# A hybrid decoder trunk: two layer norms applied after the up projections they feed, and the conv stage's weight remainders moved to GpSimd

## The edit

Two parts.

**Conv stage.** POOL makes the weight remainders of w_in from the second chunk of pair 1 on, and those of w_out's first pair. DVE does 28 taps (16 of the last tile) and no such remainders; ACT makes 3 products (15 for the last tile), POOL adds these 3 to DVE's sum. `u_seg` has two copies.

**Norms 1 and 3.** The up projection of the first half (up00, up10) multiplies the centred but unscaled stream times the gain, split into `xh`, `xl` tile by tile during the residual; two more columns hold gain and bias, so its matmuls have 322 columns. After each group DVE scales the accumulator by 1/deviation and adds the mean's and the bias's share (`normalized`), and ACT writes the gate to `gate_f`. POOL normalises one tile of `xr` for each up pair, three operations of 128x320; during down00 and down10 ACT and DVE split the normalised stream into `xh`, `xl` again, for up01 and up11. PE closes the sums between the first two chunks of the up projection.

```diff
-POOL_TAPS = 12
+POOL_TAPS = 3
...
+            def lo_part(p, ip, par_, j):
+                slot, n = 2 * par_ + j, p.kt * P
+
+                pool.wait_ge(hi_ready, splits(p, ip, par_, j))
+                pool.tensor_tensor(w_lo[:, slot, 0:n], w_raw[:, slot, 0:n], w_hi[:, slot, 0:n], ALU.subtract
+                                   ).then_inc(lo_ready, 1)
...
+            for i in range(KD):
+                lo_next(i, 0, 1)
+                lo_next(i, 1, 0)
+                if i:
+                    add_products(i - 1)
...
+                lo_next(i, 1, 1)
+                if i + 1 < KD:
+                    lo_next(i + 1, 0, 0)
...
+            def normalize(l):
+
+                pool.wait_ge(neg_mean_ready, l + 1)
+                pool.wait_ge(z_ready, KD * (l + 1))
+                for k in range(KD):
+                    pool.wait_ge(h_ready, KF * l + k + 1)
...
+                        pe.wait_ge(columns_ready, 2 * l + 2)
+                        project_chunk(up, 0, 0, 0, xh, xl, (z_ready, KD * l), T + 2)
+                        close_moments(before, 2 * l + 1)
+                        project_chunk(up, 0, 0, 1, xh, xl, (z_ready, KD * l), T + 2)
+                        project_group(up, 0, 1, xh, xl, cols=T + 2)
+                        project_pairs(up, xh, xl, cols=T + 2)
...
+            def scale_hi(l, k):
+
+                act.activation(xh[:, k, 0:T], xr[:, k, :], ACT.Identity, scale=par("mix_g")[:, k + KD * l, :]
+                               ).then_inc(z_hi_ready, 1)
...
+            for i in range(KD - 1):
+                taps(i, 0, EARLY_TAPS)
+                if i == 2:
+                    add_shift(1)
+                gate(i + 1)
+                taps(i, EARLY_TAPS, DVE_TAPS)
+                join(i)
...
+                        def normalized(par_, done):
+
+                            dve.wait_ge(multiplied, group_done(p, i, par_))
+                            dve.tensor_copy(w_gb[:, par_, :], acc[par_][:, T:T + 2]).then_inc(gb_taken, 1)
+                            dve.tensor_tensor(part[:, :], acc[par_][:, 0:T], rstd, ALU.mult
+                                              ).then_inc(bank_read[par_], 1)
+                            dve.wait_ge(gb_taken, 2 * d + par_ + 1)
+                            dve.wait_ge(bank_read[par_], bank_count(p, i))
+                            dve.scalar_tensor_tensor(part[:, :], neg_mean[:, :], w_gb[:, par_, 0:1], part[:, :],
+                                                     ALU.mult, ALU.add).then_inc(done, 1)
```

More of the change, by code:

```diff
@@ L290, in _ @@
                 if hi < KD:
[L291 removed]
+                    sp.wait_ge(applied, KD * FULL_NORMS[4] + hi)
                 else:
@@ L318, in _ @@
[L318 to L325, removed]
+                    else:
+                        pool.wait_ge(vector_part, i + 1)
@@ L356, in _ @@
             center(4, xr)
-            pool.wait_ge(state_saved, 16 * KD)
+            for parity in range(2):
+                pool.wait_ge(state_saved[parity], 8 * KD)
             pool.wait_ge(kv_saved, 64)
@@ L851, in body, with rewrite_x @@
                     square(n, 2 * ip + 1, xr[:, 2 * ip + 1, :], work[:, 1, :])
+                    if l is not None:
+                        scale_hi(l, 2 * ip + 1)
                 pairs(p, body, first=1)
-            residual(ph["w_out"], 1)
-            norm(1, xr, ACT.Identity, "mix_g", "mix_b", 0, after["w_out"], RHS_MIX0)
+            residual(ph["w_out"], 1, delayed=0)
+            split_hi(after["w_out"], 0, 1, chunks=(1,))
+            moments(1)
+            def rewrite_x(p, l):
+                act.wait_ge(multiplied, 2 * p.base)
+                def body(ip, end):
+                    for par_ in range(2):
+                        k = 2 * ip + par_
+                        act.wait_ge(x_ready, KD * (l + 1))
+                        act.copy(xh[:, k, 0:T], xr[:, k, :]).then_inc(xh_ready, 1)
+                        split_next(p, ip, par_, end)
+                pairs(p, body)
             def ffn(l):
@@ L900, in _ @@
             ffn(0)
-            norm(2, xr, ACT.Identity, "ffn_g", "ffn_b", 0, after["down01"], RHS_FFN0)
+            norm(2, xr, ACT.Identity, "ffn_g", "ffn_b", 0, after["down01"], RHS_FFN0, xh)
             weights_only(ph["w_kv"])
@@ new lines, in _, with moments @@
+            taps(KD - 1, 0, LAST_TAPS, LAST_TAPS)
+            join(KD - 1, LAST_TAPS)
+            dve.wait_ge(products_summed, LAST_PRODS)
+            dve.wait_ge(vector_part, KD)
+            dve.tensor_tensor(conv_y[:, KD - 1, :], conv_d[:, :], pt[0][:, 0:T], ALU.add).then_inc(shifted, 1)
+            dve.wait_ge(lo_ready, splits(ph["w_out"], 0, 1, 1))
+            norm(0, conv_y, None, RHS_CONV, (conv_h, conv_l))
+            def moments(n):
+                dve.wait_ge(moments_ready, n + 1)
+                dve.wait_ge(mean_squared, n + 1)
+                dve.tensor_tensor(rstd, ot[:, 0:T], work[:, 0, :], ALU.subtract).then_inc(var_ready, 1)
+                dve.wait_ge(std_ready, n + 1)
+                dve.reciprocal(rstd, rstd).then_inc(rstd_ready, 1)
+                dve.wait_ge(rstd_ready, n + 1)
+                dve.scalar_tensor_tensor(neg_mean[:, :], shift, -1.0, rstd, ALU.mult, ALU.mult
+                                         ).then_inc(neg_mean_ready, 1)
@@ L1220, in residual_only @@
                 pairs(p, body)
-            residual(ph["w_out"], 1.0, 1)
-            norm(1, xr, after["w_out"], RHS_MIX0)
+            residual(ph["w_out"], 1.0, 1, delayed=0)
+            split_lo(after["w_out"], 0, 1, chunks=(1,))
+            moments(1)
             def ffn(l, n_norm, rhs):
```

512 lines of the change are left out of this document (311 added, 201 removed).

## The computation

```python
def conformer_conv(x, prev, w_in, b_in, w_dw, b_dw, g_n, b_n, w_out, b_out):   # layer 0's mixer
    a, gate = jnp.split(x @ w_in + b_in, 2, axis=-1)
    u = a * jax.nn.sigmoid(gate)
    u, new_prev = causal_dwconv(u, prev, w_dw, b_dw)        # 31 taps per channel
    u = jax.nn.silu(layer_norm(u, g_n, b_n))
    return u @ w_out + b_out, new_prev

def conv_ffn(x, prev, w_up, w_dw, b_dw, w_down):            # both layers, D_FF = 5632
    g, v = jnp.split(x @ w_up, 2, axis=-1)
    g, new_prev = causal_dwconv(g, prev, w_dw, b_dw)        # 3 taps per channel
    return (jax.nn.gelu(g, approximate=False) * v) @ w_down, new_prev
...
        x = layer_norm(DN_ALPHA * x + mix, ln_mix_g[l], ln_mix_b[l])     # the norm that feeds up
        f, st = conv_ffn(x, ffn_prev[l], f_w_up[l], f_w_dw[l], f_b_dw[l], f_w_down[l])
        x = layer_norm(DN_ALPHA * x + f, ln_ffn_g[l], ln_ffn_b[l])
```

## Where the time went without the edit

| | us |
|---|---|
| median of three runs (lowest, highest) | 2710.97 (2708.19, 2712.36) |
| the profiled execution, its own time | 2711.76 |
| its span, first to last instruction | 2710.0 |
| PE busy in the span | 2612.2 |
| DVE busy | 1485.2 |
| ACT busy | 1158.7 |
| POOL busy | 245.9 |

### Profiler output for the unedited kernel

One profiled execution on the slowest core, in us unless ns is written; L12 is line 12 of the kernel. 1 busy time (PEld: TensorE's weight loads), 2 busy tenths in 40 slices (PEclk: granted clock), 3 DMA queues, 4 the chain that ended last, 5 costly groups with the idle time before them and its releaser, 6 DMA issues.

```text
span 2710.0 us, 48000 instructions
## 1 busy us (share of the span) xinstructions
PE 2612.2 (96%) x17560; PEld 2560.1 (94%) x17560; DVE 1485.2 (55%) x2203; ACT 1158.7 (43%) x1923; POOL 245.9 (9%) x209
## 2 busy tenths in 40 slices
PE   8999798999999999999989989899999999999997
PEld 7998798999999999999988869899999999999997
DVE  7999756444533445454556645654454334544454
ACT  6777635433422333433354433444343223343333
POOL 4887101000000000000010000100000000000001
PEclk9999899999999999999989969999999999999999
DMA  7544343444444444454443303344445434444542
GB/s 272 140 133 132 96 149 112 143 154 149 163 153 144 136 154 142 152 177 147 139 135 107 109 32 120 120 136 151 153 142 174 149 126 154 145 150 149 176 149 82
DMA packets 115065, 382.41 MB, mean 141 GB/s; under 512 B 29472, under 2 KB 29856, under 8 KB 114720
## 3 DMA queue, kind: packets, MB, share of 16 engines
q1 hardware_dynamic: 95328, 373.20, 41.9%
q0 software_dynamic: 992, 6.25, 0.7%
q10 hardware_dynamic: 18688, 2.21, 0.6%
HBM read 375.32 MB, written 8.27 MB: 142 GB/s over the span
## 4 chain that ended last, share of the span: by engine, by line
PE 86%; DVE 7%; ACT 3%; POOL 2%; issue 1%; ACTq 0%; DMA 0%; SPq 0%; POOLq 0%; DVEq 0%
PE acc L380 27%; PE acc L381 26%; PE acc L382 26%; DVE sc L1115 2%; POOL taps_pool L314 2%; DVE w_lo L994 1%; PE acc L406 1%; ACT prods L798 1%; PE acc L407 1%; PE acc L408 1%; DVE xl L1016 1%; PE ot L668 0%; PE ot L670 0%; ACT xr L731 0%; PE pt L567 0%
## 5 line engine op out<-in xcount | busy, mean ns | idle before, releaser
L380 PE MATMUL acc<-xh,w_hi 128*128 128x320 f32 x3968 | 1233.1, 311 | 12.8 <-DVE w_lo L994 11.6
L382 PE MATMUL acc<-xh,w_lo 128*128 128x320 f32 x3968 | 1227.1, 309 | 0.0
L381 PE MATMUL acc<-xl,w_hi 128*128 128x320 f32 x3968 | 1227.0, 309 | 0.0
L688 ACT CAST w_hi<-w_raw 128x1024 fp32r<-128x1024 f32 (+1 forms) x648 | 699.1, 1116 | 551.3 <-PE acc L382 524.0
L994 DVE TENSOR_TENSOR w_lo<-w_raw,w_hi 128x1024 fp32r<-128x1024 f32 (+1 forms) x648 | 833.7, 1326 | 159.7 <-ACT w_hi L688 159.7
L380 PEld LDWEIGHTS acc<-xh,w_hi 128*128 128x128 f32 x3968 | 745.0, 188 | 27.8 <-DVE w_lo L994 18.2
L381 PEld LDWEIGHTS acc<-xl,w_hi 128*128 128x128 f32 x3968 | 745.2, 188 | 0.4
L382 PEld LDWEIGHTS acc<-xh,w_lo 128*128 128x128 f32 x3968 | 745.1, 188 | 0.0
L380 PE MATMUL acc<-hh,w_hi 128*128 128x320 f32 x1408 | 435.3, 309 | 0.0
L381 PE MATMUL acc<-hl,w_hi 128*128 128x320 f32 x1408 | 434.3, 308 | 0.0
L382 PE MATMUL acc<-hh,w_lo 128*128 128x320 f32 x1408 | 434.3, 308 | 0.0
(11 more groups left out here) (186 smaller groups left out, 1527.8 us busy)
## 6 DMA issues: line engine op xcount, KB each, us to landing
w_raw<-in_up SPq DMA_DIRECT2D x352, 512.0 KB, 4.1
w_raw<-in_down SPq DMA_DIRECT2D x128, 704.0 KB, 4.6
w_raw<-in_w_in SPq DMA_DIRECT2D x64, 512.0 KB, 6.1
w_raw<-in_w_out SPq DMA_DIRECT2D x32, 512.0 KB, 4.3
w_raw<-in_w_q SPq DMA_DIRECT2D x32, 512.0 KB, 4.4
w_raw<-in_w_o SPq DMA_DIRECT2D x32, 512.0 KB, 4.2
w_raw<-in_w_kv SPq DMA_DIRECT2D x8, 512.0 KB, 4.4
out_y<-xr SPq DMA_DIRECT2D x4, 640.0 KB, 3.0
```

Of the source, the lines that this page charges most:

```text
L380: pe.matmul(out, wh, hi[:, k, :], start=first, stop=False)
L381: pe.matmul(out, wh, lo[:, k, :], start=False, stop=False)
L382: mm = pe.matmul(out, wl, hi[:, k, :], start=False, stop=last)
L688: act.copy(w_hi[:, slot, 0:n], w_raw[:, slot, 0:n]).then_inc(hi_ready, 1)
```

## Forecast, written ahead of the run

PE, busy 96% of the span, was taken as the bound. Terms −17.5 + 0.4 − 3.8 − 28.1 + 3.7 = −45.3 us took 2711.76 to 2666.5, given as median 2666, range 2659 to 2688.

## Timing with the edit

Run time went down by 1.5%.

The changed kernel takes 2669.03 us (median of 4 runs, 2665.03 to 2673.51), the kernel before, in the same session, 2710.9: a ratio of 0.985, interval 0.983 to 0.987. The prediction said 2666, range 2659 to 2688.

What follows compares the result with a forecast made beforehand.

Steps and rivals of the forecast that it cites:

- w_in, −17.5: In w_in's loop, PE instead of VectorE sets the pace, 15.16 us a pair, winning back the 17.5 us lost.
- Rivals A: In w_in, GpSimd's remainders at half the rate, 4.8 us each, PE waiting 7.6 in each pair: 2781 us; chance 0.07.
- C: In w_in, VectorE's taps take 0.549 us rather than 0.464 beside POOL, so w_in wins nothing: 2684 us; chance 0.11.
- The start, +0.4: At w_in's start, POOL's three transfers stand ahead of a remainder of pair 2, ready some 0.4 us late for PE.
- The end of the conv stage, −3.8: From w_in's loop to w_out's first matmul, the last gate no longer waits and the mean is read earlier: 3.8 us gained.
- The unsure part: At the conv stage's end, PE's 15 product sums at 1.2 GHz would take the gain, with up to 4 us lost.
- The seams, −28.1: From w_out to up00 and w_o to up10, 29.48 and 29.46 us become 15.4 each: 28.1 us gained.
- Rival D: At the seams, 1/deviation comes 3 to 8 us later, PE waits twice up to 5: 2676 us; chance 0.10.
- 322 columns, +3.7: In up00 and up10, two more columns cost 0.92 ns per matmul, 3.7 us without the seam pairs; bounds nothing to 14.
- Up pairs: In the up projections, VectorE needs 10.6 us a pair against PE's 14.2, so PE keeps the pace.
- rival B: In up pairs, POOL's normalisation blocks VectorE, whose pair becomes 13.3 to 15.3 us: up to 35 us back, 2701; chance 0.06.

Runs made afterwards that it cites:

- e1: Changed kernel with GpSimd's three transfers (ffn_in and two cache copies) started behind w_in's loop instead of in its second round; 2667.75 us.
- e9: Changed kernel with the three transfers behind w_in's loop (as e1) and sixteen useless matmuls ahead of the product sums (as e3); 2667.5 us.
- e10: Kernel of e9 with 40 more useless matmuls in each of the two waits behind norms 0 and 2; 2666.2 us.
- e2: Changed kernel with the remainder of pair 2's last chunk moved ahead of additions and transfers in GpSimd's second round of w_in; 2672.6 us.
- e3: Changed kernel with sixteen useless 128x320 matmuls ahead of the 15 product sums at the end of the conv stage; 2663.1 us.
- e6: Changed kernel with the closing moment sums of norms 1 and 3 ahead of the up projection's first 24 matmuls instead of behind them; 2668.5 us.
- e7: Changed kernel with one of GpSimd's four weight remainders in each w_in pair made twice; 2671.3 us, one run.
- e11: Changed kernel with a fourth transfer of 2.6 MB (x into y) behind GpSimd's three; PE's wait in w_in's loop 7.5 us, total time not given.
- e5: Changed kernel with up00 and up10 multiplying 320 columns instead of 322, so the output is not the reference's; 2661.4 us.
- e12: Changed kernel with up00 and up10 multiplying 324 columns instead of 322, and tiles widened to match; 2668.0 us, one time.
- e4: Changed kernel with everything from norm 1 on as before, keeping the changed conv stage and the wider xh and xl tiles; 2688.8 us.
- e8: Changed kernel with two of GpSimd's four weight remainders in each w_in pair made twice; 2705.6 us, one run.

## Review

### Why the prediction was right, step by step

- *w_in, −17.5.* The steps hold: VectorE's pair 14.0 (14.1), GpSimd's 12.1 (13.1, additions 0.9 instead of 1.16), PE's 15.16, the loop 226.4 where nothing disturbs it (225.8). Rivals A and C didn't occur: the remainder took 2.4, the taps 0.462.
- *The start, +0.4.* This is the term that was mis-sized. It counted the transfers as time on GpSimd and not as 2.3 MB beside the weights. In the six executions above, the loop lost 0.8 to 5.8 us over 225.8, 2.5 in the mean; 1.9 of them go with the transfers (e1, e9, e10).
- *The end of the conv stage, −3.8.* 25.9 fell to 23.48, or to 21.8 where the clock didn't fall in the sums (e2, e3, e6, e7, e11): −2.4 or −4.1. The unsure part was named, PE's clock, and it was that.
- *The seams, −28.1.* 15.44 us each, 28.06 won. Rival D didn't occur: PE is busy for 15.44 of the 15.44 us, so 1/deviation was in time.
- *322 columns, +3.7.* Mis-sized, inside its bounds: 1.8 ns each against 320 columns of the same tiles, 7.6 us (e5), not 0.92. Against the kernel before it is 1.53 ns, since out of tiles 322 apart 320 columns run 0.28 ns faster, a gain that the prediction didn't have and that shows in up01 and up11 as well (309.8 to 309.2 us each).
- *Up pairs.* VectorE is busy for 9.2 us of 14.2 (10.6 at most), so rival B had no ground. GpSimd's two-scalar operation took 1.79 us (0.88 to 2.96), and VectorE's own operation on `part` 0.69 beside GpSimd's, 0.55 without.

The sum by parts, from the runs: conv stage −19.8 (−20.9 predicted), wider tiles −2.3 (not predicted), norms −19.8 (−28.1 + 3.7 = −24.4). The last is short by 4.6, of which the columns' price is 3.9 (7.6 - 3.7). So the mechanisms were right, and that the time came within 3 us is in part luck: the columns and the transfers' bytes cost more than was charged, and the tiles gave back 2.3 us that weren't counted. The range reached to 2688 for rivals that didn't come.

### What to carry to other kernels

A transfer that an engine starts costs twice, its issue on the queue and its bytes beside whatever else is on the way; cost both, and ask what waits for that traffic just then. A normalisation that is linear can be put behind the projection that follows it, which takes a seam of 29 us down to the matmuls in it, for the price of the columns that carry the gain and bias. A profile is one execution: where its time is at the edge of the others' (2673.51 of 2665 to 2673.5), look at the same stage in other traces before a loss in it is explained. When one part of a change is taken out to price the other, look for what it leaves behind; here it was the wider tiles.

### What the runs showed of the hardware that was not expected

- Behind a matmul of 322 columns the next one starts 1.8 ns later than behind one of 320 out of the same tiles, behind one of 324 only 2.5 (e5, e12), and 320 columns run 0.3 to 0.7 ns faster out of tiles that are 322 or 324 numbers apart than out of tiles of 320.
- A VectorE subtraction with both inputs in SBUF took 3.85 and 3.96 us instead of 0.54 beside GpSimd's subtractions, past the end of one of them (e9, e10), while in the changed kernel and in e1 the same subtraction, beside the same work, took 0.54 and 0.55. The next tile's took 1.62 beside GpSimd's last one, 0.48 where GpSimd was done (e9).
- Behind an idle time of 2.33 us between two of PE's float32 sums the granted clock was at half, 1.2 GHz, for 3.4 us or more of the sums in six executions (the kernel, e1, e4, e5, e8, e12) and stayed at 2.4 GHz in four (e2, e6, e7, e11).
- Three transfers of 2.3 MB started by GpSimd stretched the time from issue to landing of the weights' 512 KB loads beside them from 4.3 to 8.5 us, four of 4.9 MB to 13.5 (medians of four loads; e1, the kernel, e11).
